# Moving silu, the weighting of k, the states' products and softplus within the slot loop of a hybrid mLSTM layer

### What is the reference?

```python
def mlstm_branch(pm, conv_w, conv_b, b_i, b_f, state):
    qk = silu(dwconv3(pm[..., :2 * MLSTM_W], conv_w, conv_b, axis=1))     # 3 taps along the tokens
    q, k = qk[..., :MLSTM_W], qk[..., MLSTM_W:]
    vm = pm[..., 2 * MLSTM_W:3 * MLSTM_W]
    log_i = gates[:, :, 0] + b_i
    log_f = log_sigmoid(gates[:, :, 1] + b_f)
    ...
def step(carry, inp):                    # chunk by chunk, per direction and head
    ...
    C = w_old * C + einsum('bhs,bhsd,bhse->bhde', w_k, kc, vc)
    n = w_old * n + einsum('bhs,bhsd->bhd', w_k, kc)

_, _, ctx_state = mlstm_branch(ctx_modulated @ w_in, ..., zero_state)
hx = x * (1 + sc1) + sh1;  px = hx @ w_in
ya = gmlp_mix(...);  hb, o_pre, _ = mlstm_branch(px, ..., ctx_state)
x = layer_norm(ALPHA * x + g1 * mixer_out(ya, hb, o_pre, ...))
x = layer_norm(ALPHA * x + g2 * conv_ffn(x * (1 + sc2) + sh2, ...))
```

### What does the change do?

In the slot loop alone, calls change places. On ScalarE, silu of block h is issued after the centre tap of block h+1 (with one more wait, for the tap buffer); `slot_weights` goes from the third to the fourth block; softplus (`slot_gates`) goes from the end of a group to the first block of the next; the own tokens' softplus goes from the third to the fourth block. On PE, `k_T` goes from blocks 0 and 1 to blocks 1 and 2, `slot_sums` from block 1 to block 2, `state_mm` to the fourth block, ahead of its `v_mm`. On VectorE, `k_weight`, `slot_totals` and `slot_exponent` go one block later, and `state_add` goes into the group after, behind its first taps. Nothing is added to or taken from the arithmetic.

```diff
--- before.py
+++ after.py
@@ -620,19 +620,19 @@
             sl = GROUPS[n][0]
             for h in range(4):
                 k_mm(n, h)
+                if n and h == 3:
+                    state_mm(n - 1)
                 if h < GT[n]:
                     v_mm(n, h)
-                if h == 1 and n in B_FIRST:
+                if h == 2 and n in B_FIRST:
                     slot_sums(BLOCK_OF[n])
-                if n and 2 * h < GT[n - 1]:
-                    k_T(n - 1, h)
+                if n and h in (1, 2) and 2 * h <= GT[n - 1]:
+                    k_T(n - 1, h - 1)
                 if h == 3 and n in B_LAST and n < NG - 1:
                     slot_gates(BLOCK_OF[n] + 1)
                 if h == 1 and n == NG - 1:
                     pe.wait_ge(s_win, 256)
                     own_gates()
-                if n and h == 2:
-                    state_mm(n - 1)
         gate_sums(0, NT, 8)
 
 
@@ -912,6 +912,8 @@
         def k_center(n, h):
             e, W = 4 * n + h, GT[n] * 128
             act.wait_ge(s_kps, e + 1)
+            if e >= 3:
+                act.wait_ge(s_ksl, e - 2)
             act.activation(out=ktap[e % 3][:, 0:W], in_=PB[e % 2][:, 0:W], func=AF.Identity, bias=qkb[:, 4 + h:5 + h],
                            scale=cwk[:, GROUPS[n][0], h, 1:2]).then_inc(s_kc, 1)
 
@@ -937,13 +939,18 @@
                 k_center(n, h)
                 if h < GT[n]:
                     v_ev(n, h)
-                k_silu(n, h)
-                if h == 2 and n in B_FIRST:
+
+                if h:
+                    k_silu(n, h - 1)
+                elif n:
+                    k_silu(n - 1, 3)
+                if h == 0 and n in B_FIRST and n:
+                    slot_gates(BLOCK_OF[n])
+                if h == 3 and n in B_FIRST:
                     slot_weights(BLOCK_OF[n])
-                if h == 2 and n == NG - 1:
+                if h == 3 and n == NG - 1:
                     own_softplus()
-            if n in B_LAST and n < NG - 1:
-                slot_gates(BLOCK_OF[n] + 1)
+        k_silu(NG - 1, 3)
         own_exps()
 
 
@@ -1255,20 +1262,21 @@
             for h in range(4):
                 if h == 0 and GROUPS[n][1] == 0:
                     dve.wait_ge(s_gin, BLOCK_OF[n] + 1)
-                if n and h == 3:
-                    state_add(n - 1)
                 k_taps(n, h)
-                if n and 2 * h < GT[n - 1]:
-                    k_weight(n - 1, h)
-                if h == 0 and n in B_FIRST:
+                if n >= 2 and h == 0:
+                    state_add(n - 2)
+                if n and h in (1, 2) and 2 * h <= GT[n - 1]:
+                    k_weight(n - 1, h - 1)
+                if h == 1 and n in B_FIRST:
                     slot_totals(BLOCK_OF[n])
-                if h == 1 and n in B_FIRST:
+                if h == 2 and n in B_FIRST:
                     slot_exponent(BLOCK_OF[n])
                 if h == 2 and n == NG - 1:
                     own_gates()
             if n in B_LAST and n < NG - 1:
                 slot_gates(BLOCK_OF[n] + 1)
         own_chunk_sums()
+        state_add(NG - 2)
         k_weight(NG - 1, 0)
         k_weight(NG - 1, 1)
         state_add(NG - 1)
```

### What does the profiler show before the change?

One profiled execution on the slowest core, in us unless ns is written; L12 is line 12 of the kernel. 1 busy time (PEld: TensorE's weight loads), 2 busy tenths in 40 slices (PEclk: granted clock), 3 DMA queues, 4 the chain that ended last, 5 costly groups with the idle time before them and its releaser, 6 DMA issues.

```text
span 1266.5 us, 21009 instructions; the slowest of 8 cores (1258.1 to 1266.5 us)
## 1 busy us (share of the span) xinstructions
PE 1053.2 (83%) x6470; PEld 532.9 (42%) x6470; DVE 826.8 (65%) x1882; ACT 618.4 (49%) x1181; POOL 650.9 (51%) x601
## 2 busy tenths in 40 slices
PE   1668999999988988963347777699999999999995
PEld 0134455464543443432234454344444444444442
DVE  2024565656588778786758886377777777845655
ACT  0036665545444444534658999666566566510000
POOL 3058438043037767573734776555555555435554
PEclk9888998989999999995558999799999999999998
DMA  9948965130015043252213774144464455232322
GB/s 189 235 141 251 215 206 200 68 104 31 2 34 180 30 158 104 80 163 103 67 64 105 182 204 149 67 58 51 52 72 52 51 64 62 47 120 100 134 100 84
DMA packets 110318, 138.63 MB, mean 109 GB/s; under 512 B 55296, under 2 KB 62720, under 8 KB 110208
## 3 DMA queue, kind: packets, MB, share of 16 engines
q1 hardware_dynamic: 52688, 113.56, 27.4%
q0 software_dynamic: 55504, 23.06, 15.7%
q10 hardware_dynamic: 2016, 0.67, 0.3%
HBM read 137.24 MB, written 23.07 MB: 127 GB/s over the span
## 4 chain that ended last, share of the span: by engine, by line
PE 58%; DVE 14%; ACT 10%; issue 10%; DMA 4%; POOL 2%; DVEq 0%; POOLq 0%; ACTq 0%; another core or an unknown queue 0%; SPq 0%
PE pball L833 23%; PE pball L851 11%; PE pball L580 6%; PE pball L589 5%; PE pball L642 4%; DMA s_arena<-w_ada 3%; ACT s_arena L1070 3%; PE pball L521 2%; DVE s_arena L1327 2%; DVE s_arena L1325 2%; ACT s_arena L1052 1%; ACT s_arena L1032 1%; PE pball L649 1%; POOL s_arena L1623 1%; DVE s_sty L1314 1%
## 5 line engine op out<-in xcount | busy, mean ns | idle before, releaser
L833 PE MATMUL pball<-s_arena 128*128 128x512 bf16 x1344 | 293.1, 382 | 2.0 <-ACT s_arena L1070 2.0
L833 PEld LDWEIGHTS pball<-s_arena 128*128 128x128 bf16 x1344 | 132.1, 98 | 162.8 <-issue 6.1
L1560 POOL TENSOR_SCALAR s_arena<-s_arena,s_mod 128x512 bf16<-128x512 f32 (+1 forms) x144 | 110.8, 788 | 162.0 <-PE pball L589 62.7
L851 PE MATMUL pball<-s_arena 128*128 128x512 bf16 x672 | 145.4, 379 | 0.9 <-DMA s_arena<-w_down 0.9
L1108 ACT ACTIVATE s_xt<-pball,s_fcb,s_fcw 128x512 f32<-128x512 f32 x112 | 87.1, 778 | 82.6 <-PE pball L833 82.6
L1670 POOL TENSOR_TENSOR s_arena<-s_xt 128x512 bf16<-128x512 f32 x56 | 71.2, 1272 | 98.9 <-ACT s_xt L1099 98.9
L1501 DVE SCALAR_TENSOR_TENSOR s_xt<-pball,s_fcw,s_xt 128x504 f32<-128x504 f32 x112 | 82.7, 739 | 57.7 <-ACT s_xt L1108 57.4
L642 PE MATMUL pball<-s_arena 128*128 128x512 bf16 x512 | 116.4, 379 | 3.5 <-ACT s_xt L952 3.0
L580 PE MATMUL pball<-s_arena 128*128 128x512 bf16 (+1 forms) x448 | 110.5, 395 | 1.2 <-DVE s_arena L1208 1.2
L589 PE MATMUL pball<-s_arena 128*128 128x512 bf16 x416 | 103.7, 394 | 0.0
L1204 DVE SCALAR_TENSOR_TENSOR s_arena<-pball,s_cwk,s_arena 128x511 f32<-128x511 f32 (+1 forms) x56 | 39.9, 712 | 93.8 <-ACT s_arena L915 93.0
(11 more groups left out here) (208 smaller groups left out, 2083.7 us busy)
## 6 DMA issues: line engine op xcount, KB each, us to landing
s_arena<-xoT SPq DMA_DIRECT2D x12, 2048.0 KB, 10.2
s_arena<-w_ada SPq DMA_DIRECT2D x64, 256.0 KB, 3.7
s_arena<-w_up POOLq DMA_DIRECT2D x42, 256.0 KB, 4.8
s_arena<-w_ada SPq DMA_DIRECT2D x4, 2048.0 KB, 40.1
s_arena<-xT SPq DMA_DIRECT2D x4, 2048.0 KB, 8.6
s_xt<-x SPq DMA_DIRECT2D x16, 512.0 KB, 4.5
x1s<-s_arena SPq DMA_DIRECT2D x16, 512.0 KB, 2.7
s_arena<-x1s SPq DMA_DIRECT2D x16, 512.0 KB, 3.7
```

Source lines behind the costliest of these rows:

```text
L833: mm = pe.matmul(PB[2 * (u % 4) + w], lhsT=w_up[fc % NWU][:, w, k, :], rhs=h2T[:, k, g * 512:(g + 1) * 512], start=(k == 0), stop=(k == 7))
L851: mm = pe.matmul(PB[b + hlf], lhsT=gT[fc][:, i * 128:(i + 1) * 128], rhs=w_dn[fc][:, hlf * 512:(hlf + 1) * 512], start=(fc == 0), stop=(fc ...
L1560: ins = pool.tensor_scalar(out=hTs[sl % 2][:, k, g * W:(g + 1) * W], in0=xin[:, k, :], scalar1=mod[:, 8 + k, vec:vec + 1], scalar2=mod[:, ...
```

### What were the times without the change?

| what | value |
|---|---|
| time, median of 3 runs | 1267.67 us (1267.67 to 1270.57) |
| profiled execution, its time / its span | 1268.42 us / 1266.5 us (slowest of 8 cores, 1258.1 to 1266.5) |
| busy, share of the span | PE 83%, VectorE (DVE) 65%, GpSimd (POOL) 51%, ScalarE (ACT) 49% |
| busy in the 116 us from 220 us | PE 111.89, DVE 72.45, ACT 58.85 us; granted clock 0.97 |
| busy in the 40 us from 130 us | PE 35.53, DVE 24.14, ACT 23.89 us; granted clock 0.91 |

### Faster or slower?

The kernel now needs 2.5% more time.

The changed kernel took 1300.2 us (median of four runs, 1296.89 to 1310.49) against 1269.12 us: a ratio of 1.0252, with a 95% interval of 1.0184 to 1.0319. It is slower, as forecast, but by 31 us and not by 13, outside the stated range.

The account below looks back on a forecast made before the run. PE was taken to bound the slot loop. Gate waits 11.2, clock 6, context groups 2, state addition 4 and own softplus 1, less 11 won, made +13 us: 1281 us, range 1271 to 1290.

Parts of the forecast that it names:

- The new wait at the gates: After each group's last v product PE waits for eviction, silu, table load and exponents: 2.8 us, groups 2 to 5, 11.2 us.
- the context groups: Two groups that already end in the loop at the gates; the change lengthens it by perhaps 2 us together.
- What could be won: Transposes' waits for silu of the group's last block, 9.1 us, plus some 2 us in clock: about 11 us at most.
- The waits for VectorE that come in their place: State addition with its switch of directions stands ahead of the second block's taps; the gate sums wait behind: about 4 us.
- The clock: Slow products after the four gate waits lose about 6 us; some 2 us return where the wait for silu goes.
- The own softplus: Issued a block later, it holds the last gate sums: about 1 us net.
- The sum itself: Slot loop: 11.2 + 6 + 2 + 4 + 1 - 11 = +13 us, which nothing behind the slots can take up.
- The other way out: ScalarE far enough ahead: weights hold PE under a microsecond a group, 11 us almost whole, 1259 us; chance of faster 0.12.

### Why the prediction had the direction right and the size wrong

The main cause is one line. ScalarE works out the gate weights in the fourth block of a group instead of the third, behind the eviction of that group's last v product; PE's next gate products wait for those weights, because the weights' operations read the PSUM bank that these products write, so PE stands still for eviction 0.60, silu 0.62, table load 1.28 and exponents, 3.0 to 3.3 us at the end of each of groups 2 to 5. With this line alone put back, and all the rest of the change kept, the kernel took 1269.0 us in place of 1300.2, a ratio to the kernel before of 0.9974 in place of 1.0252 (the kernel before took 1273.0 us beside it and 1269.1 beside the whole change). On one core (core 2, which the rows here are of), the slot loop got back 28.1 us: 14.3 of waits at the gate products, 3.6 of waits at the gate sums, 0.6 of other waits, and 9.6 that are nearly all products running faster again.

- **The new wait at the gates (forecast 2.8 us in each of four groups): right.** It measured 3.27, 3.10, 3.11 and 3.00 us. With the context groups the forecast was 13.2 us more at the gate products; core 2 shows 11.0 more (8.1 to 19.1).
- **What could be won (forecast 9.1 us of silu's waits): right.** The transposes no longer wait for silu (8.9 us to none).
- **The waits for VectorE that come in their place (forecast about 4 us): the step that failed first.** k is now weighted later, and the state addition with its switch of directions stands ahead of the second block's taps; the gate sums, the states' products and the transposes wait for VectorE: 7.0 us before, 16.9 after, 9.9 more. So the gain was real and was all given back. With every part of the gates put back, the same exchange shows by itself (silu's waits 8.9 to 1.3 us, VectorE's 7.0 to 17.7); the waits at the gates fell there as well (8.1 to 3.7), and that kernel is 0.45% faster than the one before.
- **The clock (forecast 6 us lost and 2 won back, net 4): mis-sized.** The slot loop of core 2 grew by 27.2 us, of which 17.9 are waits; the other 9.3 us are nearly all products that took longer. The four new waits were priced about right (6 forecast, 7.8 measured), but the 2 won back are not to be seen: on this core eight products behind the longest wait for silu of the kernel before (2.7 us) had taken 1.89 us already. Behind each of the four waits the next products ran slowly (3.57 us for eight against 1.89 after the 3.10 us one, the lower of the clock's two levels, 1.2 and 2.4 GHz), and the granted clock between 110 and 220 us fell from 0.97 to 0.88. With the weights' line put back it was 0.97 again, and 9.6 of the 28.1 us that the slot loop got back were not waits. The Trainium skill (TensorE: Matmul & The Clock Gate, section HAM oscillation) describes a loop that pays the drop of the clock anew on every turn because each turn has a wait; this trace agrees, with four turns of it.
- **The own softplus (forecast 1 us net): mis-sized.** PE waited 3.4 us for it, and as long with the weights' line put back.
- **The sum itself: the terms do not add.** Between the forecast (+13 us) and core 2 (+27) stand 6 us of VectorE's waits, 5 of the clock and 2 of the own softplus, less 2 at the gates; the rest, some 3, was not taken apart. Besides, the forecast priced each new wait as if it came on top of all that was left. In the kernel before, moving the weights' line alone brought the gates 10.8 us more of waits and cost 4.6 us (ratio 1.0036): with PE standing at the gates, the gate sums' 3.7 us and 2.9 us of silu's waits vanished, and behind two of the four waits the clock held. All of the gates' part alone cost 0.53%, the part with silu, k and the states alone gained 0.45%; together they cost 2.5%. In the changed kernel the same line brought the gates 14.3 us more, there were no waits for silu left to take up, and those for VectorE did not shrink (13.0 us with the line put back, 16.9 with it), so the whole stop was paid, and the clock fell in every group. Why VectorE's waits did not shrink is not shown: with softplus and the sums put back and the weights late, those of the gate sums did (6.0 us to 1.0), and that kernel was still 1.65% slower than the one before.
- **Which move is the partner.** Putting softplus and the sums back, with weights and own softplus left late, still gave 1.0165, so softplus is not it. The partner is among silu one block later, the later weighting and the moved states' work; those were not taken apart further. The weights also stand behind silu of the third block, which makes the wait 3.0 to 3.3 us where it is 2.5 to 2.75 with the weights alone; the weights late but ahead of silu, with the rest as changed, were not tried.
- **The other way out (weights hidden, 1259 us): it did not come**, but the kernel with the weights back in the third block (1269.0 us) and the one with all gates back (1267.6 us) show what the rest was worth: 0.26% and 0.45% less than the kernel before.
- **From core 2 to the measured time:** core 2 lost 27 us and the time, that of the slowest of eight cores, rose by 31. Two of the four executions, the profiled one among them, had cores at a mean granted clock under 0.91 (1302.89 and 1310.49 us); the other two, with all cores between 0.915 and 0.920, took 1297.5 and 1296.9 us, 28 above the kernel before's 1269.1. So some 3 of the 4 us go with that lower clock.

ScalarE switches between the table for silu and that for exponents at 1.28 us each time, once within every wait at the gates. The Trainium skill (ScalarE: Activation LUTs, sections Table sets and What ACT_TABLE_LOAD costs) advises to batch calls by set and gives about 2.7 us for a switch, 1.28 of it the load and the rest a drain; the rows here have the 1.28 us alone (the exponents start 0.02 us behind the load), and that is the figure used.

### What carries over to other kernels?

Before a call on a helper engine is moved one step later, follow what it releases on the bound engine: here an operation of 0.15 us released the next gate products, and one step later meant behind the eviction of the last product that the bound engine had to finish first, which makes a closed loop with no slack. Price a new wait together with the waits that it replaces and with the clock after it; parts that cost 0.5% and gain 0.45% alone cost 2.5% together. When a change of many moves loses, put back the single move that closes such a loop before judging the rest.
